# Router logits with the weights stationary in four column groups, and the first expert block picked by rows

## The edit

The router weights become the stationary operand: each of the eight 128-row parts, widened with zeros to 32 columns, goes to one of four groups of 32 columns of the array, with 128 tokens moving. The four partial sums are copied from PSUM to `ht` and added by a matmul with a 0/1 matrix `experts`, the copied sums stationary, which also turns them to tokens on the partitions. Tile 1's logits and its turning back now stand ahead of the turn of tile 2, and ScalarE modulates both halves of tile 1 ahead of the scale of tile 2. The router weights are loaded later, by GpSimd's queue, into the tile `kw` that the mLSTM is done with. The first block is picked with `sel` stationary and 512 columns of `Hn` moving, in two halves; the halves are copied to SBUF and turned, and the first expert pass waits for the first half ahead of weight unit 0 and for the second ahead of unit 2. One low-part split of VectorE moves ahead of its wait for the ranks.

```diff
         for grp in range(2):
             comb[[32 * half + grp, 64 + 32 * half + grp], 2 * half + grp] = 1.0
     cols["comb"] = comb
+    experts = np.zeros((128, NE))
+    for j in range(4):
+        experts[32 * j + np.arange(NE), np.arange(NE)] = 1.0
+    cols["experts"] = experts
     cols["dir"] = np.stack([(p < 8), (p >= 8)], 1)
     cols["iota8"] = np.tile(np.arange(8), (128, 1))
     cols["iota16"] = np.tile(np.arange(16), (128, 1))
...
         pcol = sb("pcol", [128, 13])
         psc, hgc, ngc = pcol[:, 0:4], pcol[:, 4:12], pcol[:, 12:13]
         rbb = sb("rbb", [128, NE])
-        rwt = sb("rwt", [128, KT, NE])
+        rwt = kw[:, :, :].rearrange("p a (k n) -> p (a k) n", n=32)
         bgi = sb("bgi", [16, 1])
         bgf = sb("bgf", [16, 1])
         m0c = sb("m0c", [16, 1])
...
             if st < 2:
                 keep_clock(pe, 18)
             else:
-                pe_logits(pe, 0)
-                pe_hn(pe, 0)
+                for t in range(2):
+                    pe_logits(pe, t)
+                    pe_hn(pe, t)
             pe_turn(pe, st + 1, 2)
             if st < 2:
                 keep_clock(pe, 6)
             else:
-                pe_logits(pe, 1)
+                pe_logits_sum(pe, 0)
+                pe_logits_sum(pe, 1)
                 pe_logits(pe, 2)
-                pe_hn(pe, 1)
-                pe_hn(pe, 2)
+                pe_hn(pe, 2, (0,))
+                pe_logits_sum(pe, 2)
+                pe_hn(pe, 2, (1,))
 
         def keep_clock(pe, n, bank=7):
 
...
                 act_upper(act, st + 1, 2, 0)
                 act_upper(act, st + 1, 2, 1)
                 return
-            act_mod(act, st + 1, 1, (0,))
+            act_mod(act, st + 1, 1, (0, 1))
             act_rstd(act, ch, st, 2)
-            act_mod(act, st + 1, 1, (1,))
-            act_hn(act, 0)
+            for t in range(2):
+                act.wait_ge(logits_made, t + 1)
+                act.activation(*copy_logits(t), ACT.Copy).then_inc(logits_copied, 1)
+                if t == 0:
+                    act_hn(act, 0)
             act_mod(act, st + 1, 2, (0,))
             act_hn(act, 1)
             act_hn(act, 2)
...
 
         HN_BANKS = ((6, 7), (2, 3), (4, 5))
 
+        LOGIT_BANK = (0, 1, 0)
+
         def pe_logits(pe, t):
             wait_h32(pe, 3, t)
+            if t == 0:
+                pe.wait_ge(att_loaded, 80)
             for k in range(KT):
-                last = pe.matmul(PS[:, 0, NE * t:NE * t + NE], H32[:, k, 128 * t:128 * t + 128], rwt[:, k, :],
-                                 start=(k == 0), stop=(k == KT - 1))
+                at = 32 * (k % 4)
+                last = pe.matmul(PS[at:at + 32, LOGIT_BANK[t], 128 * t:128 * t + 128], rwt[:, k, :],
+                                 H32[:, k, 128 * t:128 * t + 128], start=(k < 4), stop=(k >= 4))
+            last.then_inc(logits_made, 1)
+
+        def pe_logits_sum(pe, t):
+            pe.wait_ge(logits_copied, t + 1)
+            last = pe.matmul(PS[:, 0, T + NE * t:T + NE * t + NE], ht[:, 128 * t:128 * t + 128], C("experts"),
+                             start=True, stop=True)
             if t == TT - 1:
                 last.then_inc(route_step, 1)
 
-        def pe_hn(pe, t):
-            for half in range(2):
+        def copy_logits(t):
+
+            return ht[:, 128 * t:128 * t + 128], PS[:, LOGIT_BANK[t], 128 * t:128 * t + 128]
+
+        def pe_hn(pe, t, halves=(0, 1)):
+            for half in halves:
                 for k in range(4):
                     last = pe.transpose(PS[:, HN_BANKS[t][half], 128 * k:128 * k + 128],
                                         H32[:, 4 * half + k, 128 * t:128 * t + 128], C("ident"))
...
                       skip_group_check=True).then_inc(route_step, 1)
 
             pe.wait_ge(hn_copied, 6)
-            pe.wait_ge(sel_made, 1)
-            banks = token_banks(0, False)
-            for k in range(KT):
+            pe.wait_ge(route_step, 5)
+            for half in range(2):
                 for t in range(TT):
-                    last = pe.matmul(PS[:, banks[k // 4], 128 * (k % 4):128 * (k % 4) + 128],
-                                     Hn[:, t, 128 * k:128 * k + 128], sel[:, t, :], start=(t == 0), stop=(t == TT - 1))
-            last.then_inc(tok_turned[0], 1)
+                    last = pe.matmul(PS[:, 6 + half, :], sel[:, t, :], Hn[:, t, 512 * half:512 * half + 512],
+                                     start=(t == 0), stop=(t == TT - 1))
+                last.then_inc(hn_turned, 1)
+            for half, bank in enumerate(token_banks(0, False)):
+                pe.wait_ge(hn_copied, 7 + half)
+                for k in range(4):
+                    last = pe.transpose(PS[:, bank, 128 * k:128 * k + 128],
+                                        hsn[0][:, 512 * half + 128 * k:512 * half + 128 * k + 128], C("ident"))
+                last.then_inc((hn_turned, tok_turned[0])[half], 1)
 
         def act_hn(act, t):
             for half in range(2):
...
         def act_route(act, ch):
             act.wait_ge(route_step, 2)
             act.activation(e2[:, :, 1:2], e2[:, :, 0:1], ACT.Exp).then_inc(gap_exp, 1)
-            act_tokens(act, 0, 0, False)
+            act.wait_ge(hn_turned, 7)
+            act.activation(hsn[0][:, 0:512], PS[:, 6, :], ACT.Copy).then_inc(hn_copied, 1)
+            for half, bank in enumerate(token_banks(0, False)):
+                if half == 0:
+                    act.wait_ge(hn_turned, 9)
+                else:
+                    act.wait_ge(tok_turned[0], 1)
+                act.activation(Hh[:, 4 * half:4 * half + 4, 0:128], PS[:, bank, :].rearrange("p (k n) -> p k n", k=4),
+                               ACT.Copy).then_inc(hsh_made[0], 1)
 
         def dve_route(dve, ch):
             bc3 = lambda x: x.unsqueeze(1).to_broadcast([128, TT, NE])
             one = C("small", 128, 1, 1)
             dve.memset(acum[:, 0, :], 0.0)
+            dve.wait_ge(logits_made, TT)
+            dve.tensor_copy(*copy_logits(2)).then_inc(logits_copied, 1)
             dve.wait_ge(route_step, 1)
-            ch.step(dve.tensor_tensor(lg, PS[:, 0, 0:3 * NE].rearrange("p (t e) -> p t e", t=TT), bc3(rbb[:, :]),
+            ch.step(dve.tensor_tensor(lg, PS[:, 0, T:T + 3 * NE].rearrange("p (t e) -> p t e", t=TT), bc3(rbb[:, :]),
                                       ALU.add))
             for t in range(TT):
                 last = dve.max(top8[:, t, :], lg[:, t, :])
...
             ch.step(dve.tensor_tensor(acum[:, 2, :], asum[:, 0, :], asum[:, 1, :], ALU.add))
             dve.tensor_tensor(acum[:, 3, :], acum[:, 2, :], asum[:, 2, :], ALU.add).then_inc(route_step, 1)
 
+            dve_unit_lo(dve, RING - OUT_LAST)
             dve.wait_ge(route_step, 4)
             rank = PS[:, 1, 0:3 * NE].rearrange("p (t e) -> p t e", t=TT)
             ch.step(dve.scalar_tensor_tensor(slf, asum[:, :, 0:1].to_broadcast([128, TT, 2]), FAR,
                                              rank[:, :, 0:1].to_broadcast([128, TT, 2]), ALU.mult, ALU.add))
             for t in range(TT):
                 last = dve.tensor_scalar(sel[:, t, :], C("iota_far"), slf[:, t, 0:1], None, ALU.is_equal)
-            last.then_inc(sel_made, 1)
-            dve.tensor_copy(rkc, PS[:, 1, 0:4 * NE].rearrange("p (t e) -> p t e", t=4)).then_inc(sel_made, 1)
-            for v in range(RING - OUT_LAST, RING):
+            last.then_inc(route_step, 1)
+            dve.tensor_copy(rkc, PS[:, 1, 0:4 * NE].rearrange("p (t e) -> p t e", t=4)).then_inc(route_step, 1)
+            for v in range(RING - OUT_LAST + 1, RING):
                 dve_unit_lo(dve, v)
+            dve.wait_ge(hn_turned, 8)
+            dve.wait_ge(hn_copied, 7)
+            dve.tensor_copy(hsn[0][:, 512:D], PS[:, 7, :]).then_inc(hn_copied, 1)
             dve_tokens(dve, 0, 0, False)
             dve.wait_ge(gap_exp, 1)
             ch.step(dve.tensor_scalar(wts[:, :, 1:2], e2[:, :, 1:2], 1.0, None, ALU.add))
...
 
             for w, (kind, c, q) in enumerate(E_ORDER):
                 s = slot(w)
+                if w in (0, 2) and isinstance(p, int):
+                    pe.wait_ge(hsl_made[0], 1 + w // 2)
+                elif w == 0:
+                    pe.wait_ge(hsl_made[0], 2 * p + 2)
                 if w == 0:
-                    pe.wait_ge(hsl_made[0], 2 * p + 2)
                     if twin:
                         pe.wait_ge(hsl_made[1], 2 * p)
                     elif n2 is not None:
...
             pool.wait_ge(c_out[1], 16 * HM)
             pool.wait_ge(m_out, 32)
             pool.wait_ge(mh_lo, HM)
+            ch.step(pool.memset(rwt, 0.0))
+            pool.dma_start(rwt[:, :, 0:NE], a["router_w"][0].rearrange("(k p) e -> p k e", p=128)).then_inc(att_loaded, 16)
             pool_norm_load(pool, 2)
             pool_experts(pool, ch)
 
...
             sp_ = Splits(act, True)
```

(16 more changed lines are left out.)

## The program it belongs to

```python
def _moe_swiglu(h, router_w, router_b, w_gu, w_down):      # h (1, T, 1024), T = 128 and 256, all float32
    logits = jnp.einsum('btd,de->bte', h, router_w)         # router_w (1024, 8)
    logits = logits + router_b
    top_val, top_idx = lax.top_k(logits, 2)
    top_w = jax.nn.softmax(top_val, axis=-1)
    combine = jnp.sum(jax.nn.one_hot(top_idx, 8) * top_w[..., None], axis=-2)
    out = jnp.zeros(h.shape)
    for e in range(8):
        out = out + combine[..., e:e + 1] * _swiglu(h, w_gu[e], w_down[e])   # expert width 1792
    return out
# before it: x = LayerNorm(alpha * x + gate * mixer), h = x * (1 + scale) + shift
```

## Where the time went without the edit

| | us |
|---|---|
| median of 3 runs | 1468.74 (1465.43 to 1471.28) |
| profiled execution, its own time | 1464.95 |
| its span | 1463.3 |
| PE busy | 1382.3 (94%) |
| DVE busy | 886.1 (61%) |
| ACT busy | 725.0 (50%) |
| POOL busy | 212.0 (14%) |

### One profiled run, no edit

The page is one execution under the profiler, slowest core; times in us unless marked ns, Lnnn a source line. Parts: engine busy times, 40 slices in busy tenths (PEclk is TensorE's granted clock), DMA queues, the critical chain, the costliest instruction groups (busy, mean ns, idle before and its releaser), DMA issues.

```text
span 1463.3 us, 20876 instructions
## 1 busy us (share of the span) xinstructions
PE 1382.3 (94%) x6966; PEld 1139.1 (78%) x6966; DVE 886.1 (61%) x1182; ACT 725.0 (50%) x1120; POOL 212.0 (14%) x278
## 2 busy tenths in 40 slices
PE   6989889999999989998979899999999999999997
PEld 2766468999999979986657788888888888878884
DVE  0325557463333475323885597655555899999997
ACT  1323555332333353322444586444444888888883
POOL 1010000070000002203420453200000610000010
PEclk9999989999999999999999799999999999999999
DMA  9796654459444424437665599766655999999991
GB/s 346 221 308 214 202 194 128 145 181 370 120 128 130 139 64 130 131 125 254 208 214 194 171 381 373 256 186 204 216 187 181 336 382 377 384 374 380 378 361 58
DMA packets 255110, 341.23 MB, mean 233 GB/s; under 512 B 16910, under 2 KB 210732, under 8 KB 254908
## 3 DMA queue, kind: packets, MB, share of 16 engines
q1 hardware_dynamic: 241354, 299.55, 61.9%
q0 software_dynamic: 12400, 40.67, 7.4%
q10 hardware_dynamic: 1282, 0.04, 0.0%
HBM read 318.12 MB, written 21.02 MB: 232 GB/s over the span
## 4 chain that ended last, share of the span: by engine, by line
PE 83%; DVE 8%; ACT 3%; issue 3%; DMA 2%; SPq 0%; POOL 0%; DVEq 0%; ACTq 0%
PE PS L2212 25%; PE PS L504 14%; PE PS L2219 12%; PE PS L480 7%; PE PS L481 7%; PE PS L482 7%; PE PS L623 2%; PE PS L2187 1%; DMA raw<-in_w_in_a 1%; DMA BIG<-in_poolm 1%; ACT BIG L1555 1%; PE PS L648 1%; DMA raw<-in_ada_w 1%; PE PS L1799 1%; DVE Hl L2085 1%
## 5 line engine op out<-in xcount | busy, mean ns | idle before, releaser
L456 DVE TENSOR_TENSOR wlo<-raw,whi 128x1024 fp32r<-128x1024 f32 x130 | 168.1, 1317 | 230.9 <-ACT whi L453 230.8
L2017 DVE TENSOR_TENSOR wlo<-BIG,whi 128x1024 fp32r<-128x1024 f32 x192 | 239.3, 1262 | 68.8 <-ACT whi L2013 67.3
L2013 ACT ACTIVATE whi<-BIG 128x1024 fp32r<-128x1024 f32 x192 | 202.8, 1060 | 66.3 <-PE PS L2212 39.7
L2212 PE MATMUL PS<-whi,Hh 128*128 128x512 f32 x560 | 223.3, 399 | 2.3 <-DVE Hl L2085 2.2
L2212 PE MATMUL PS<-whi,Hl 128*128 128x512 f32 x560 | 219.3, 392 | 0.0
L2212 PE MATMUL PS<-wlo,Hh 128*128 128x512 f32 x560 | 219.1, 391 | 0.0
L480 PE MATMUL PS<-Hh,whi 128*128 128x384 f32 (+1 forms) x624 | 209.0, 335 | 4.8 <-DVE Hl L787 3.0
L481 PE MATMUL PS<-Hl,whi 128*128 128x384 f32 (+1 forms) x624 | 207.7, 333 | 0.0
L482 PE MATMUL PS<-Hh,wlo 128*128 128x384 f32 (+1 forms) x624 | 207.5, 333 | 0.0
L2017 DVE TENSOR_TENSOR wlo<-raw,whi 128x1024 fp32r<-128x1024 f32 x144 | 177.2, 1242 | 48.0 <-ACT whi L2013 46.6
L2013 ACT ACTIVATE whi<-raw 128x1024 fp32r<-128x1024 f32 x144 | 152.2, 1059 | 57.2 <-PE PS L2219 30.9
(11 more groups left out here) (388 smaller groups left out, 1960.9 us busy)
## 6 DMA issues: line engine op xcount, KB each, us to landing
raw<-in_moe_w_gu SPq DMA_DIRECT2D x224, 256.0 KB, 6.0
BIG<-in_moe_w_gu SPq DMA_DIRECT2D x224, 256.0 KB, 6.1
raw<-in_ada_w SPq DMA_DIRECT2D x96, 512.0 KB, 5.0
BIG<-in_moe_w_down SPq DMA_DIRECT2D x80, 512.0 KB, 7.7
raw<-in_ffn_w_gu SPq DMA_DIRECT2D x44, 512.0 KB, 4.9
raw<-in_w_in_c SPq DMA_DIRECT2D x32, 512.0 KB, 4.0
raw<-in_moe_w_down SPq DMA_DIRECT2D x32, 512.0 KB, 7.3
scr_tok<-BIG POOLq DMA_DIRECT2D x28, 512.0 KB, 9.9
```

What stands on the lines that cost most here:

```text
L456: self.eng.tensor_tensor(wlo[:, s, :], raw[:, s, :], whi[:, s, :].bitcast(f32), ALU.subtract).then_inc(lo_made, 1)
L2013: act.activation(whi[:, slot(v), :], moe_raw(v), ACT.Copy).then_inc(hi_made, 1)
L2017: dve.tensor_tensor(wlo[:, slot(v), :], moe_raw(v), whi[:, slot(v), :].bitcast(f32), ALU.subtract).then_inc(lo_made, 1)
L2212: last = pe.matmul(PS[:, 6 * b + c % 2, :], lhs, wt[:, s, 512 * k:512 * k + 512], start=(q == 0 and k == 0 and lhs is h and wt is whi), st ...
```

## On the chip

New time over old: 0.9974, so close to no change.

| | before | after |
|---|---|---|
| median, us | 1465.83 (1464.71 to 1471.31) | 1463.63 (1460.71 to 1465.88) |
| ratio, with its 95% interval | | 0.9974 (0.9962 to 0.9987) |
| profiled execution, its span, us | 1463.3 | 1461.7 |
| last product to logits, us | 12.82 | 10.69 |
| selection matrix to first expert matmul, us | 10.57 | 10.25 |

The medians lie 2.20 us apart. The means of the 14 executions each, 1467.13 and 1463.39 us, lie 3.74 us apart, which agrees with the ratio.

A forecast was written before the change was run, and what follows sets the result against it. One dependent path was taken to set the time: logits, ranks, selection, split, first expert pass. Its gains summed to about 3 us if the clock dips, 5.4 us if not; 3.7 us was taken, so 1465.0 us, range 1460.5 to 1469.0.

The forecast's parts named there:

- a clock that dips: Case for the whole route: TensorE's clock falls and the summed gain is about 3 us.
- one that stays up: Case for the whole route: TensorE's clock does not fall and the summed gain is 5.4 us.
- Logits 2.3 us earlier: Start of the route: only tile 2's sixteen instructions follow the last modulation, logits near 812.8 instead of 815.12 us.
- the copy and the sum: End of the logits: copying the partial sums and the summing matmul take about 1 us.
- Column groups at less than the old price: Tile 2's sixteen logit instructions: 1 us, estimated below the 1.85 us of sixteen with 8 columns moving.
- VectorE's early split fits its wait for the ranks: Ahead of the ranks: the split that VectorE takes early fits within its wait for them.
- Selection starts at half clock, recovers, and takes about 7.7 us: Selection's 12 instructions: 5.1 us at full clock, twice that at 1.2 GHz, about 7.7 us recovering within; before, 8.54 us.
- Selection and what follows gain 0.5 us: Selection, turning of the first half and start on half the tokens together: a gain of only 0.5 us or so.
- turning the first half: After the first half of selection: turning it adds about 1 us, while the copy hides behind the second half.
- the start on half the tokens: First expert pass: starting the experts on half the tokens gives back 0.7 us.
- Later passes start with full weight buffers, so that the saving survives: Expert passes after the first: weight buffers are full at their start, so what the path saves should survive to the end.

## Afterwards

### Why the prediction was right on the time, and where its steps missed

The forecast was 1465.0 us, 3.7 us or 0.25% below the first measurement of before; measured were 1463.63 us and a ratio of 0.9974, interval 0.9962 to 0.9987. The 3.7 us lay between 3 us, forecast for a clock that dips, and 5.4 us for one that stays up. In the trace the clock dipped and the route became 2.62 us shorter, so its steps bear out the lower figure; that the ratio comes so near to 3.7 us is partly luck. The main cause is the logits' shorter path: the column groups with the order that leaves one tile behind the last modulation. With these, the router weights loaded late, and every tile's place and everything behind the logits as before, the kernel took 1462.48 us, ratio 0.9970 (0.9957 to 0.9982), as much as the whole change. The same kernel without the column groups took 1465.35 us, 0.9985 (0.9973 to 0.9996). These two intervals overlap, but both kernels were timed against the same executions of before: their means lie 4.7 and 1.8 us below it, 2.9 us apart, and nine of the ten executions with the groups took at most 1463.37 us, nine of the eleven without them at least 1464.11. The wider sets do not overlap either: four kernels with the groups and no clock filler lie at 0.9970 to 0.9975, five variants without them at 0.9985 to 1.0009. How the rest divides between order and late load stays open: alone they gave 0.9995 and 0.9992, neither clear of 1, and no run kept the groups without the order. What the change does behind the logits adds nothing that the times show: 0.9975 with it and 0.9970 without, every tile in its old place.

- *Logits 2.3 us earlier.* Right: 12.82 us after the last product before, 10.69 after, so 2.13 us, and 10.69 or 10.70 in all five traces with the column groups. The last tile's logits were put at 1 us and took 1.08, the copy and the sum at about 1 us and took 1.29. That 1 us fits is partly luck: sixteen such instructions took 0.64 us at full clock, and in all five traces the last tile's ran at clock 0.50. What the step did not see is that the old form has no one price. Its route took 25.93 us in one trace and 29.16 in another with the same order and forms, only the load of the router weights standing elsewhere, as the clock fell late or early. The same tile's logits took 1.95 us at full clock in the first of these and 3.23 us, mostly at half clock, in the other, so the fall cost them about 1.3 us; in the new form it costs 1.08 - 0.64 = 0.44 us. The worth of the change is thus partly that its logits are too short to lose much to the clock. The times agree: the executions spread over 2.8 to 5.9 us in each of those four kernels with the groups, and over 7.7 to 9.1 us in each of the five without. That this spread is the clock's is argued and not shown, since one execution of each was traced.
- *Column groups at less than the old price.* Right: sixteen instructions in 0.64 us, against 1.85 for the old form at full clock. The Trainium skill, "TensorE: Matmul & The Clock Gate", "Part 3: Packing small matmuls — row/col tiling", says that small matmuls addressed to different tiles of the array can run at the same time; the trace agrees: eight turning instructions with 128 columns moving over the whole array took 0.88 us, so sixteen one after the other would take 1.76 us, an estimate from these, and the sixteen in groups took 0.64.
- *VectorE's early split fits its wait for the ranks.* This missed. The ranks were ready at 817.50 us and VectorE took them up at 817.88: the split costs 0.36 us on the path. With the split put back VectorE followed within 0.02 us.
- *Selection starts at half clock, recovers, and takes about 7.7 us.* The mechanism was right and the term too small: 8.37 us, at clock 0.50 until shortly before 825 us. With filler matmuls in the waits ahead of it the clock was at 1.00 from before its start to its end, selection took 5.39 us and the kernel 1459.71 us, ratio 0.9945. So 3 us were left lying.
- *Selection and what follows gain 0.5 us.* About right as a net, 10.57 to 10.25 us or 0.32, because two errors nearly cancel: selection itself gained 0.17 us instead of about 0.8, and turning the first half cost 0.45 us instead of about 1. The row form is no gain: with the old selection in its place, and the start on half the tokens kept, the route was 25.60 us instead of 25.98, the kernel 1463.36 us. What pays for it is the start on half the tokens, priced at 0.7 us: VectorE's low part ahead of the experts took 0.70 us instead of 1.30. The second half was ready 0.95 us after the first matmul.
- *Later passes start with full weight buffers, so that the saving survives.* The end was right and the step missed what happened inside. From the first expert matmul to the first final sum it took 609.84 us before and 609.99 after, but passes of one block came every 60.74 us instead of 61.22, while weights arrived at 374 GB/s instead of 382, and in the last pass TensorE stood still for 2.8 us. Neither comes from the route. Widening the constants by 8 columns moved the tiles behind them by 32 bytes, and dropping the tile of the router weights moved those behind it back by 256. The large scratch tile, into which weights land, went from 162304 bytes, a multiple of 256, to 162080, 32 bytes past one; of the eight places for weights in it, four had begun at a multiple of 256 and four 80 bytes past one. That placement alone, on the kernel before, gave 60.75 us, 372 GB/s and the same standstill in the last pass, with ScalarE waiting 4.27 us for a weight transfer, at a time of 1.0009 (0.9996 to 1.0021). The change with every tile back in place had 61.24 us, 381 GB/s, no such standstill, and kept the whole gain, 0.9975. The Trainium skill, "DMA: Bandwidth & Descriptors", "How a descriptor splits into AXI transactions", says that a descriptor which does not start on a multiple of 256 bytes also fetches the bytes below its start, which go unused and still cost. The lower rate, 372 against 381 GB/s, agrees in direction only: what moved here is where the weights land and not where they are fetched. No run shows the transactions, which of the moved tiles lowered the rate, or why the matmuls became a little quicker.

The local 2.62 us of one pair of traces lie within the timed gain, 0.13% to 0.38%, or 1.9 to 5.6 us, toward its low end. A pair of traces cannot say more, since the old route has different lengths: 28.60 us in the kernel before, and 26.74 and 27.06 us with only the tiles moved or only the router weights loaded late.

### What to carry to other kernels

Keep short, narrow matmuls that sit on a dependent path few and packed, and put whatever does not depend on the last tile ahead of it: work that spans several us there is priced by a clock that one trace shows only once. Before one trace's saving is believed, look at a second execution of the same instructions, and at the addresses: adding a constant or dropping a tile moves all tiles behind it. Filling the waits ahead of a long stretch of matmuls was worth as much here as the whole change.

### What the hardware showed that was not expected

- With the old logits in the new order and the router weights loaded late, the granted clock was 1.00 in two stretches of 3 us, with TensorE busy 3.00 and 2.99 us, and 0.53 in the next, busy all 3.00 us with narrow logit matmuls and transposes. No idle time stood ahead of this fall.
- Moving the tiles behind the constants by 32 bytes, and the large scratch tile by 224, changed the rate of the weight stream from about 381 to 372 GB/s and the passes from 61.2 to 60.7 us, in opposite directions for the time. Which of the moved tiles does either is not shown.
- At a clock that began at half and came back on the way, 512 float32 columns moving were no better than four times 128: 8.37 us in 12 instructions, 8.45 us in 48. At full clock throughout they took 5.39 and 5.61 us, so the 0.45 us of turning costs more than the form saves.
